# Seventeen small parameter loads issued by ScalarE instead of SyncE

### Which function is being tuned?

```python
def first_block(x, norm1_g, w_in, q_norm_g, k_norm_g, attn_sink, ...):
    h = rmsnorm(x, norm1_g[l])
    proj = h @ w_in[l]                      # 1024 x 4352
    q, k, v, cb, cc, cx, g_attn, g_conv = jnp.split(proj, SPLIT_POINTS, axis=-1)
    q = rmsnorm(q.reshape(b, s, N_HEADS, HEAD_DIM), q_norm_g[l])
    k = rmsnorm(k.reshape(b, s, N_KV_HEADS, HEAD_DIM), k_norm_g[l])
    attn = windowed_gqa(partial_rope(q, cos, sin), partial_rope(k, cos, sin), v, attn_sink[l])
    conv = short_gated_conv(cb, cc, cx, conv_w[l], conv_b[l])
    x = x + (sigmoid(g_attn) * (attn @ w_attn_proj[l]) + sigmoid(g_conv) * (conv @ w_conv_proj[l])) @ w_out[l]
    x = x + hierarchical_moe(rmsnorm(x, norm2_g[l]), w_router_group[l], b_router_group[l], ...)
    return x

def second_block(...):                      # two layers, each:
    h = h + mixer(rms_norm(h, attn_norm[layer]))
    h = h + sqrelu_mlp(rms_norm(h, mlp_norm[layer]), mlp_w1[layer], mlp_w2[layer])
    return rms_norm(h, final_norm)
```

### What does the change do?

The loop over the 17 later loads leaves SyncE's program, where it stood ahead of the fourth ring load, and goes into ScalarE's program, behind the last tile of the first norm. The loads, their order, their targets and the semaphore that counts them stay as they are.

```diff
             sp.wait_ge(const_loaded, CONST_LOADS * 16)
             for name, pieces, last in plan:
-                if name == in_ring[RING]:
-                    for dst, src in later_loads:
-                        sp.dma_start(dst, src).then_inc(params_loaded, 16)
                 if name == "experts":
                     experts()
                     sp.wait_ge(picked[NT - 1], 32)
@@
             evac(JOBS["vec"], vec[:, :], 64)
             for t in range(1, NT):
                 norm_tile(0, t)
+            for dst, src in later_loads:
+                act.dma_start(dst, src).then_inc(params_loaded, 16)
             copied(act, JOBS["vec"])
             act.wait_ge(const_loaded, CONST_LOADS * 16)
```

### Where does the old version spend its time?

How to read it: one execution, slowest core, us unless ns; L and a number is a source line. 1 busy time by engine, 2 the same in 40 slices (tenths; PEclk the granted TensorE clock), 3 DMA queues, 4 the chain that set the end, 5 groups by cost and what they waited for, 6 DMA issues and landing times.

```text
span 2155.1 us, 27179 instructions
## 1 busy us (share of the span) xinstructions
PE 1944.2 (90%) x10953; PEld 1503.1 (70%) x10953; DVE 753.1 (35%) x1731; ACT 708.6 (33%) x1307; POOL 679.8 (32%) x387
## 2 busy tenths in 40 slices
PE   7998998587777599988999999999989999999998
PEld 6877878532222395445988888888857797888886
DVE  2261343511110442865232222232366723222223
ACT  5123541301111423146432232242166724222232
POOL 2343213000000330025434444442135633444442
PEclk9999999689999698899999999999989999999999
DMA  6232103679997631110223232211400021222210
GB/s 220 83 113 78 40 1 137 253 281 422 421 422 320 206 118 39 39 40 1 79 79 114 82 115 81 99 61 59 118 1 2 2 79 64 93 96 100 96 61 39
DMA packets 82318, 256.24 MB, mean 119 GB/s; under 512 B 10352, under 2 KB 13616, under 8 KB 69904
## 3 DMA queue, kind: packets, MB, share of 16 engines
q1 hardware_dynamic: 75360, 229.44, 28.9%
q0 software_dynamic: 3728, 13.50, 1.8%
q10 hardware_dynamic: 3104, 11.54, 1.3%
HBM read 241.89 MB, written 12.58 MB: 118 GB/s over the span
## 4 chain that ended last, share of the span: by engine, by line
PE 81%; DVE 9%; issue 5%; ACT 3%; DMA 1%; POOL 1%; DVEq 0%; SPq 0%; ACTq 0%; POOLq 0%
PE psA L1256 53%; PE psS L1527 6%; PE psA L1507 2%; PE psA L1128 2%; PE psA L1138 2%; PE psO L1704 2%; DVE big L2775 1%; PE psT L1741 1%; DVE small L2773 1%; PE psA L1611 1%; PE psA L1439 1%; ACT tok L1773 1%; PE psO L1316 1%; PE psT L1348 1%; PE psS L1732 1%
## 5 line engine op out<-in xcount | busy, mean ns | idle before, releaser
L979 POOL TENSOR_TENSOR w_lo<-ring,w_hi 128x2048 fp32r<-128x2048 f32 (+2 forms) x43 | 195.0, 4535 | 283.0 <-ACT w_hi L1773 283.0
L2254 DVE TENSOR_TENSOR x<-psA,x 128x512 f32<-128x512 f32 (+1 forms) x176 | 108.8, 619 | 325.2 <-PE psA L1256 320.5
L1773 ACT ACTIVATE w_hi<-ring 128x2048 fp32r<-128x2048 f32 (+2 forms) x65 | 117.5, 1808 | 236.4 <-PE psA L1256 236.3
L1256 PE MATMUL psA<-w_hi,hid_hi 128*128 128x512 f32 x512 | 178.5, 389 | 0.0
L1256 PE MATMUL psA<-w_lo,hid_hi 128*128 128x512 f32 x512 | 178.4, 389 | 0.0
L1256 PE MATMUL psA<-hT_hi,w_hi 128*128 128x512 f32 x504 | 176.6, 389 | 0.0
L1256 PE MATMUL psA<-hT_hi,w_lo 128*128 128x512 f32 x488 | 171.7, 389 | 0.0
L1773 ACT ACTIVATE big<-psA 128x512 f32<-128x512 f32 (+8 forms) x157 | 68.6, 460 | 299.7 <-PE psA L1256 150.0
L2254 DVE TENSOR_TENSOR scr<-scr 128x512 f32<-128x512 f32 (+2 forms) x69 | 62.2, 904 | 275.5 <-ACT hid_hi L1773 275.4
L1256 PE MATMUL psA<-w_hi,hid_lo 128*128 128x512 f32 x384 | 149.4, 389 | 0.0
L1773 ACT ACTIVATE scr<-scr,stat 128x384 f32<-128x384 f32 (+3 forms) x224 | 124.3, 556 | 71.2 <-DVE stat L2936 39.1
(11 more groups left out here) (342 smaller groups left out, 4588.2 us busy)
## 6 DMA issues: line engine op xcount, KB each, us to landing
ring<-in_mlp_w SPq DMA_DIRECT2D x32, 2048.0 KB, 8.3
ring<-in_w_in SPq DMA_DIRECT2D x8, 2048.0 KB, 8.0
ring<-in_w_gate_e SPq DMA_DIRECT2D x14, 1024.0 KB, 11.8
ring<-in_w_up_e SPq DMA_DIRECT2D x14, 1024.0 KB, 14.1
ring<-in_w_down_e SPq DMA_DIRECT2D x13, 1024.0 KB, 13.8
big<-in_w_down_e SPq DMA_DIRECT2D x12, 1024.0 KB, 17.0
ring<-in_ab_w_in SPq DMA_DIRECT2D x5, 2048.0 KB, 7.9
y_dram<-big ACTq DMA_DIRECT2D x16, 512.0 KB, 8.2
```

The source lines that it names most:

```text
L979: nc.gpsimd.tensor_tensor(part(w_lo, c), raw_piece(c), part(w_hi, c).bitcast(F32), ALU.subtract)\
L1256: ins = pe.matmul(o, a, b, start=(at == 1), stop=(at == 3 * len(terms)))
L1773: return nc.scalar.activation(o, i, f, **kw)
L2254: return nc.vector.tensor_tensor(o, a, b, op)
```

### What were the times without the change?

| | |
|---|---|
| time, median of 3 runs | 2153.56 us (2152.56 to 2156.85) |
| profiled execution: its time, its span | 2156.85 us, 2155.1 us |
| mean granted clock of TensorE | 0.949 of full speed |
| busy: TensorE, VectorE, ScalarE, GpSimd | 90%, 35%, 33%, 32% |
| share of the chain that ended last: PE, DVE, issue, ACT, DMA, POOL | 81%, 9%, 5%, 3%, 1%, 1% |

### Faster or slower?

New time over old: 1.0105, so slower.

The changed kernel takes 2175.97 us (median of 4 runs, 2173.15 to 2177.54) against 2153.06 us before: ratio 1.0105, 95% interval 1.0085 to 1.0126. It is slower by some 23 us by the medians; the two profiled spans differ by 20.2 us (2175.3 against 2155.1), as the execution profiled before was the longest of its four (2156.85 us).

What follows compares the result with a forecast made beforehand. TensorE was taken to bound the stretch behind the change, its split matmuls starting later. Some 9 us of issues less 2.85 us of waiting gave 6 us; with 2 us of stall, 8 us: 2161.5 us, range 2156 to 2168.

Steps and rivals of the forecast that it cites:

- The direction: Whole kernel: slower with chance 0.79, unchanged 0.17, faster 0.04.
- the path: ScalarE's copies into hT_hi_early, GpSimd's query-weight splits, then TensorE's queries: each about 6 us later, nothing later giving it back.
- the stalls: ScalarE's queue, though empty, may stall on small packets of the query-gain and router loads: some 2 us more.
- its last wait: Second pair of key and value products also waits, as ScalarE frees their banks later; no size given.
- The issues' own time: ScalarE's stream from 19.6 us: 17 issues at 0.5 to 0.55 us with gaps take some 9 us, until 28.7.
- What an empty queue is worth: SyncE's queue stalled (4.48 us on one load) behind weights and small packets; ScalarE's is empty, stalling some 2 us.
- What SyncE gained: SyncE's gain is off the path: its next weight load needs the key and value weights' slot, freed later too.
- The strongest way to the other side: Issues run under ScalarE's last norm at 0.35 us each and never stall: 3 us, 2156.5 us, within 0.2%.

### Why was the prediction wrong in size?

The prediction said slower, by 8 us, at 2161.5 us with a range of 2156 to 2168. It came to 2175.97 us. The direction was right and the path nearly so; one term of the sum, the stalls, was far too small.

**Main cause.** The 17 DMA issues stand in ScalarE's stream ahead of its copies into hT_hi_early, the high part of the normed input, and they hold ScalarE for 24.2 us, 15 us of them stalls. Some 11 us of the stalls come from one load of 1024 small packets that all have the same row as their source. The copies start at 42.81 us instead of 22.45, the second half of the key and value products and GpSimd's splits of the query weights follow, and the query matmuls start at 58.50 us instead of 38.41. The same 17 issues put behind the early copies, where ScalarE would otherwise wait for a product, cost nothing (2150.04 us, ratio 0.9990, 0.9976 to 1.0004), though they still stall there. So the stalls cost time because of their place, and the transfers in themselves cost none.

**The path: right but for its last wait.** The prediction followed ScalarE's copies, GpSimd's splits and the queries, and said that nothing later gives the time back. The kernel after is 20.1 us late at the queries, then takes 94.75 us of split matmuls as before, and is 20.2 us late at the end. But the wait that ended last before the queries was not GpSimd's: its splits ended at 57.96 us, and the second half of the key and value products, which waited for ScalarE to empty their PSUM banks, at 58.50. The prediction named that wait in passing and gave it no price.

**The issues' own time: right.** At 0.5 to 0.55 us with the gaps the prediction gave some 9 us. The issues that did not stall took 0.33 to 0.60 us, most of them near 0.45; 17 times 0.45 to 0.5, with the gaps, is 8 to 9 us. The stretch from 18.46 to 42.63 us is thus about 9 us of issues and 15 us of stalls.

**The step that failed: the stalls.** The prediction allowed 2 us of stall, because ScalarE's queue starts empty, and put SyncE's stall in the kernel before (4.48 us on one load) down to weights and small packets. The stalls took 15 us. About 11 of these come from one load. `q_norm_g` is one row of 64 numbers that is broadcast to 128 partitions and 8 heads: 1024 packets of 256 bytes that all have that row as their source. With 1024 separate sources, of the same size and to the same places, the copies start 11.0 us earlier, at 31.77 us, and the ratio falls from 1.0105 to 1.0038. With this load issued last of the 17 they start 11.2 us earlier (2159.10 us, ratio 1.0042). The kernel before already showed it: from 28 to 34 us its DMA engines moved 80 packets per us, all under 512 bytes, where the weight transfers of 18 to 24 us came in packets of 2 KB and more, and were 7.5% busy, while SyncE's issues stalled for 6.54 and 4.48 us, one behind the other. The prediction did not look at that view; a queue that stalls while the engines stand idle isn't short of bandwidth.

**What an empty queue is worth: less than assumed.** When the slow load went back to SyncE's queue, ScalarE's issues stalled all the same, for 8.06 and 8.56 us, and the kernel took 2170.86 us (ratio 1.0092). From 30 to 36 us, within these stalls, each of the two queues moved 48 packets per us. The Trainium skill, page "DMA: Bandwidth & Descriptors", section "Issuing engines are not separate DMA queues", says that DMAs of all issuing engines run on the same 16 DMA engines and interleave; the trace agrees (289 and 291 packets in 6 us). The same section says that issuing from several engines saves only the sequencer's time to initiate a DMA, "usually small relative to the DMA itself". The trace agrees for an issue that does not stall: 0.45 us, beside 16.5 us from issue to landing of the query-gain load. The 15 us of stalls come on top, and on ScalarE they lay on the path.

**What SyncE gained: right, nothing.** It no longer stalls, but its fourth ring load needs the slot of the key and value weights, and is issued at 58.53 us, when those products end.

**The strongest way to the other side** was that the issues run under ScalarE's last norm. They do: the first starts at 18.46 us together with the last activation. That saves 1.1 us, and the stalls bury it.

**What stays open.** Some 4 us of stall remain with the slow load last or with separate sources, most of them on the router load; no run isolates them. What makes the repeated row slow is open: the run with separate sources changed the rows that are read and the steps of the source pattern together, and the key-gain load, 256 packets from one row, landed only some 0.6 us behind the slow load. Why the slow load holds back the other queue's packets too was not tried either.

### What carries over to other kernels?

A DMA issue costs the engine that makes it not only its 0.45 us but also the stalls behind slow loads, so issues belong where that engine is idle for long enough: the same 17 issues cost 20 us ahead of ScalarE's copies and nothing 20 us later, where they ended at 66.83 us, just ahead of ScalarE's next activation at 66.88. Before moving loads to another engine's stream, look at the DMA view of the stretch in which the old queue stalled: engines 7% busy beside a stalled queue point to a slow transfer, which stalls its new queue as well, and slows the queue beside it. A load like this one, one row broadcast into 1024 small packets, belongs at the end of a list of loads, where no issue stands behind it: that alone brought the copies forward by 11.2 us.

### What was not expected of the hardware?

The broadcast of one 256-byte row into 1024 packets moved some 75 to 80 packets per us in three kernels, in either queue and with all other transfers done, and 48 per us beside packets of the other queue. With 1024 separate sources of the same size its queue moved up to 904 packets in one us. One row as the source is not enough to make a load slow: from 35 to 36 us of the changed kernel, when the 256 packets of the key-gain load follow, the queue moves 391 packets.

TensorE also paid a little more than its wait. Windows of the kernel after; the columns are the stretch, its length, busy time (instructions) of the five engines, granted clock, DMA share, GB/s:

```profile
34.00:38.00 4.00, 0.00 (x0) 0.00 (x0) 0.00 (x0) 0.00 (x0) 0.00 (x0) 0.80 0.48 157
38.00:42.00 4.00, 0.00 (x0) 0.00 (x0) 0.00 (x0) 0.00 (x0) 0.00 (x0) 0.50 0.30 57
...
50.00:54.00 4.00, 4.00 (x12) 3.23 (x11) 0.00 (x0) 1.33 (x3) 4.00 (x2) 0.56 0.02 4
```

TensorE stood idle from 31.4 to 49.25 us, and the granted clock fell to 0.50, its lower level of 1.2 GHz. The second half of the key and value products then took 9.25 us. In the kernel before it took some 6.9 us, from the end of the second product to that of the fourth, as the copies that wait for them show:

```profile
31.54 0.45 ACT L1773 ACTIVATE big<-psA 128x128 f32<-128x128 f32 x2 [0.89 <-PE psA L1138]
...
38.44 0.45 ACT L1773 ACTIVATE big<-psA 128x128 f32<-128x128 f32 x2 [3.01 <-PE psA L1138]
```

Little of that reached the end: GpSimd's splits end at 57.96 us, 0.5 us before these products.
